# Depthwise convolution placed between the projection steps, adaLN modulation computed in two parts, token groups of 4, 4, 4, 4 and 3 tiles

**Profile.** How to read it: one execution, slowest core, us unless ns; L and a number is a source line. 1 busy time by engine, 2 the same in 40 slices (tenths; PEclk the granted TensorE clock), 3 DMA queues, 4 the chain that set the end, 5 groups by cost and what they waited for, 6 DMA issues and landing times.

```text
span 1123.8 us, 20260 instructions; the slowest of 8 cores (1113.7 to 1123.8 us)
## 1 busy us (share of the span) xinstructions
PE 889.0 (79%) x6980; PEld 503.1 (45%) x6980; DVE 697.8 (62%) x1054; ACT 592.8 (53%) x931; POOL 325.8 (29%) x339
## 2 busy tenths in 40 slices
PE   0142988997726545868789899999999999999994
PEld 0132644544413114767635455555555555555541
DVE  3141434343334567897739968787686686686776
ACT  2010356446513547878856575555555555555673
POOL 1300111000000030000000066566565565465674
PEclk9995999999968677999999899999999999999997
DMA  8999759323138240000094150510601502400123
GB/s 142 123 192 149 137 100 193 76 80 99 32 79 193 53 76 1 2 2 3 3 215 132 57 85 1 90 24 12 103 1 23 91 1 28 86 2 1 57 94 150
DMA packets 68261, 83.98 MB, mean 75 GB/s; under 512 B 6721, under 2 KB 55105, under 8 KB 68162
## 3 DMA queue, kind: packets, MB, share of 16 engines
q0 software_dynamic: 47136, 44.09, 25.6%
q1 hardware_dynamic: 21026, 38.60, 11.3%
HBM read 102.52 MB, written 8.39 MB: 99 GB/s over the span
## 4 chain that ended last, share of the span: by engine, by line
PE 54%; DVE 12%; DMA 11%; ACT 10%; issue 10%; SPq 2%; POOL 1%; DVEq 0%; ACTq 0%; POOLq 0%
PE psbig L606 12%; PE psbig L613 12%; PE psbig L627 12%; PE psbig L426 10%; DMA sb_wm<-w_mod 6%; PE psbig L574 3%; ACT sb_pT L691 3%; DVE sb_pT L865 2%; DMA sb_bst<-btab 2%; SPq L1051 2%; DMA sb_win<-w_in 2%; DVE sb_xm L936 1%; DMA sb_xt<-x 1%; PE psbig L504 1%; DVE sb_wout L885 1%
## 5 line engine op out<-in xcount | busy, mean ns | idle before, releaser
L1005 POOL TENSOR_TENSOR sb_vl<-sb_vl,sb_v 128x410 f32<-128x410 f32 (+1 forms) x110 | 120.8, 1098 | 242.1 <-DVE sb_vl L930 241.7
L627 PE MATMUL psbig<-sb_wdn,sb_hid 128*128 128x512 bf16 x704 | 167.5, 383 | 9.8 <-POOL sb_hid L1012 8.9
L606 PE MATMUL psbig<-sb_h2T,sb_wupg 128*128 128x412 bf16 (+1 forms) x880 | 172.2, 339 | 1.3 <-DVE sb_gl L927 1.2
L613 PE MATMUL psbig<-sb_h2T,sb_wupv 128*128 128x412 bf16 (+1 forms) x880 | 171.1, 337 | 0.0
L426 PE MATMUL psbig<-sb_hT,sb_win 128*128 128x512 bf16 (+2 forms) x704 | 138.5, 355 | 14.5 <-DMA sb_win<-w_in 11.4
L1012 POOL TENSOR_TENSOR sb_hid<-sb_sl,sb_vl 128x410 bf16<-128x410 f32 (+1 forms) x110 | 133.0, 1209 | 23.4 <-POOL sb_vl L1005 23.1
L726 ACT ACTIVATE sb_gl<-psbig,sb_fcb,sb_fcw 128x410 f32<-128x410 f32 (+1 forms) x110 | 75.9, 690 | 100.2 <-PE psbig L606 100.1
L606 PEld LDWEIGHTS psbig<-sb_h2T,sb_wupg 128*128 128x128 bf16 x880 | 86.2, 98 | 76.1 <-issue 3.8
L936 DVE TENSOR_TENSOR sb_xm<-psbig,sb_xm 128x1024 f32<-128x1024 f32 x96 | 116.0, 1215 | 6.6 <-PE psbig L627 6.4
L691 ACT ACTIVATE sb_pT<-psbig 128x896 bf16<-128x896 f32 (+1 forms) x136 | 111.3, 919 | 15.0 <-PE psbig L534 15.0
L613 PEld LDWEIGHTS psbig<-sb_h2T,sb_wupv 128*128 128x128 bf16 x880 | 86.0, 98 | 67.2 <-issue 0.2
(11 more groups left out here) (132 smaller groups left out, 1220.7 us busy)
## 6 DMA issues: line engine op xcount, KB each, us to landing
sb_wm<-w_mod POOLq DMA_DIRECT2D x24, 512.0 KB, 7.7
sb_xt<-x SPq DMA_DIRECT2D x19, 512.0 KB, 7.5
sb_xr<-x SPq DMA_DIRECT2D x16, 512.0 KB, 4.0
out<-sb_xm SPq DMA_DIRECT2D x16, 512.0 KB, 2.7
sb_u4b<-sb_uT SPq DMA_DIRECT2D x32, 135.0 KB, 3.0
sb_u4a<-sb_uT SPq DMA_DIRECT2D x32, 135.0 KB, 3.2
sb_wupg<-w_up POOLq DMA_DIRECT2D x4, 1024.0 KB, 11.1
sb_wupv<-w_up POOLq DMA_DIRECT2D x4, 1024.0 KB, 15.2
```

The lines of the kernel that those rows point to most:

```text
L606: mm = T.matmul(PS[bg][:, 0:no + 2], wupg[s][:, kc, i * 128:(i + 1) * 128], h2T[:, kc, o0:o0 + no + 2], start=(kc == 0), stop=(kc == 7))
L613: mm = T.matmul(PS[bg + 1][:, 0:no + 2], wupv[s][:, kc, i * 128:(i + 1) * 128], h2T[:, kc, o0:o0 + no + 2], start=(kc == 0), stop=(kc == 7))
L627: mm = T.matmul(PS[b0 + half][:, :], hid[:, i, t * 128:(t + 1) * 128], wdn[s][:, i, half * 512:(half + 1) * 512], start=(i == 0), stop=(i ...
L1005: G.tensor_tensor(vl[k][:, 0:no], vl[k][:, 0:no], v2[k][:, 0:no], ALU.add).then_inc(g_va, 1)
```

**Old kernel.**

| what | value |
|---|---|
| time, median of 3 runs | 1152.04 us (1127.41 to 1246.25) |
| the profiled execution | 1125.09 us, span of its slowest core 1123.8 us |
| busy over the span | PE 889.0, DVE 697.8, ACT 592.8, POOL 325.8 us |
| 28 to 56 us | PE busy 4.4, DMA engines' share 1.07, 123 GB/s |
| 56 to 84 us | PE busy 12.0, DMA share 1.09, 192 GB/s |
| 112 to 308 us (7 stretches of 28) | PE busy 172.7, ACT busy 100.1 |
| 308 to 448 us (5 stretches of 28) | PE busy 69.3, granted clock 0.67 to 0.80 |
| 448 to 560 us | PE busy 88.1, DVE 93.1, ACT 97.2, granted clock 1.00 |
| 616 to 1124 us | PE busy 481.6 of 508 |
| HBM read | 102.5 MB |

**Computes.**

```python
mod = (silu(c) @ w_mod + b_mod)                     # 6 x 1024: sh1, sc1, gt1, sh2, sc2, gt2
h  = rms_norm(x, g1) * (1 + sc1) + sh1              # hc for the 256 context tokens
q, k, v, a, g = split(h @ w_in)                     # each 512 wide; k, v of the context too
y_na = neighbourhood_attention(q, k, v, k_c, v_c)   # 8 heads of 64, window 8 x 16 + all context keys, bias
u    = a * sigmoid(g)
u    = depthwise_conv(u, conv_w, conv_b)            # width 31 along tokens
y_cv = silu(layer_norm(u, ln_g, ln_b))              # over the 512 channels
x = x + gt1 * (concat(y_na, y_cv) @ w_out)
h2 = rms_norm(x, g2) * (1 + sc2) + sh2
gate, val = split(depthwise_conv(h2 @ w_up))        # width 3, 2 x 2816 channels
x = x + gt2 * ((silu(gate) * val) @ w_down)
out = rms_norm(x, g_final)
```

**Modification.** The first third of w_mod (sh1, sc1) is now two transfers into one buffer `wmS`, with all of w_in queued right behind it; the modulation's remaining 16 blocks that are used move into the attention, one every 7 head-tiles. The convolution works in 5 blocks of 410 tokens; as soon as the group that completes a block's input has its `u`, the block's layout copy, its 4 matmul steps, its statistics and its 4 normalizing steps are put behind one projection step each, so only the last block and the context's projections are left at the end. The bias tables are 7 per head instead of 13, and their exponentials stand with the context's projections. PSUM is divided anew: 3 banks instead of 4 for the projections, 1 instead of 2 for the transposes, 2 instead of 3 pairs for the attention's scores. The square roots of ScalarE and reciprocals of VectorE in the norms become a power of -0.5 on GpSimd; sigmoid becomes tanh (with 0.5 folded into the convolution's weights); VectorE reads the convolution from PSUM instead of from a copy. The transfer of the first MLP weights and of w_out are issued at other points of the attention.

```diff
-GROUPS = [(0, 2), (2, 4), (6, 4), (10, 4), (14, 3), (17, 2)]
-GATES = (8, 9, 10, 11, 20, 21, 22, 23)
-CN = 512
-CBLOCKS = [(2048, 16)] + [(b * CN, CN) for b in range(4)]
+NTAB = 7
+GROUPS = [(0, 4), (4, 4), (8, 4), (12, 4), (16, 3)]
+MODS = (8, 9, 10, 11, 20, 21, 22, 23) + tuple(range(12, 20))
+NGATE = 8
+CN = 410
+CBLOCKS = [(0, 410), (410, 410), (820, 410), (1230, 410), (1640, 409)]
...
+def group_before(b):
+
+    return max(g for g in range(len(GROUPS)) if b in [p[0] for p in u_pieces(g)])
...
+    out = [("norm", 0), ("norm", 1), ("modS",), ("modA",), ("turn", 0), ("norm", 2), ("turn", 1), ("norm", 3), ("turn", 2), ("turn", 3)]
+    conv = []
+    for g in range(len(GROUPS) + 1):
+        nxt = front_tiles(g + 1) if g < len(GROUPS) else []
+        prep = [[("norm", nxt[0])]] if nxt else []
+            prep += [[("turn", i)] + [("norm", x) for x in nxt[j + 1:j + 2]]]
+        if g == len(GROUPS):
+            steps = [("kc", ch) for ch in range(4)] + [("vc", t) for t in range(2)]
+        else:
+            t0, ntl = GROUPS[g]
+            steps = [("k", g, ch) for ch in range(4)]
+            if nq_of(g):
+                steps += [("q", g, ch) for ch in range(4)] + [("u", g, ch) for ch in range(4)]
+            steps += [("v", t0 + j) for j in range(ntl)]
+        if g == len(GROUPS):
+            out += [("eload", h) for h in range(8)]
+        every = max(1, (len(steps) - 1) // max(1, len(prep)))
+        for k, step in enumerate(steps):
+            if prep and k % every == 0:
+                out += prep.pop(0)
+            out += [step]
+            if g < len(GROUPS) or not (conv and conv[0] and conv[0][0] == "convt"):
+                out += [x for x in conv[:1] if x]
+                conv = conv[1:]
+            if g == len(GROUPS):
+                out += [("eexp", 2 * k + i) for i in range(2) if k < 4]
+            if step == ("u", 0, 3):
+                out += [("w4",)]
+            if step[:1] == ("u",) and step[2] == 3:
+                for b in [b for b in range(NCB) if group_before(b) == g]:
+                    if ("convs", b - 1) in conv:
+                        conv.insert(conv.index(("convs", b - 1)), ("uload", b))
+                    else:
+                        conv = [("uload", b)] + conv + [None] * max(0, 4 - len(conv))
+                    conv += [("conv", b, c) for c in range(4)] + [("convs", b)] + [("convt", b, c) for c in range(4)]
+        for p in prep:
+            out += p
+    out += [x for x in conv if x]
+    out += [("modload", 0), ("modload", 1)]
+    mods = [("mod", k) for k in range(len(MODS))] + [("modB",)]
...
+        if n >= 6 and n % 7 == 6 and mods:
+            m = mods.pop(0)
+            out += [m] + ([("modload", m[1] + 2)] if m[0] == "mod" and m[1] + 2 < len(MODS) else [])
+        if n == 10:
+            out += [("wload",)]
+        if 48 <= n < 80:
+            out += [("wscale", n - 48)]
+        if n == 84:
+            out += [("load", 0)]
...
+            return (PS[1 + n % 3],) + (emptied(USES[n - 3]) if n >= 3 else (None, 0))
+
+        CBANK = (0, 4, 5, 7)
...
-            return ((0, 1), (2, 3), (6, 7))[n % 3]
+            return ((0, 1), (2, 3))[n % 2]
...
+                    for bank, ks in ((0, range(0, 6)), (5, range(6, 8))):
+                        q.wait_ge(d_ws[bank // 5], 16)
+                        for ch in range(16):
+                            for kc in ks:
+                                mm = T.matmul(PS[bank][:, ch * 2:ch * 2 + 2], wmS[:, kc, ch * 128:(ch + 1) * 128], ccb[:, kc, :],
+                                              start=(kc == ks[0]), stop=(kc == ks[-1]))
+                    mm.then_inc(p_ms, 1)
...
+                    n, bank = CBLOCKS[b][1], CBANK[c]
+                    q.wait_ge(v_mod, 2)
                     q.wait_ge(v_w4, 1)
-                    q.wait_ge(d_u4[b % 2], u4_landed(b))
-                    q.wait_ge(a_sqb, 4 * (b - 1) + c + 1)
+                    q.wait_ge(d_u4, 256 * (b + 1))
+                    if b >= 1:
+                        q.wait_ge(v_ln, tm_done(b - 1, c) - 1)
...
-                    q.wait_ge(a_ex, n - 2)
+                    q.wait_ge(a_ex, n - 1)
...
+                    A.activation(sg[ch % 2][:, 0:n], proj_bank(("gate", g, ch))[0][:, 0:n], AF.Tanh, scale=0.5).then_inc(a_sg, 1)
...
-                    A.activation(cv[:, c, 0:n], ps[:, 0:n], AF.Identity, bias=cbT[:, c:c + 1]).then_inc(a_cv, 1)
+                    q.wait_ge(p_s1, b)
+                    A.activation(cvb[:, c, 0:n], ps[:, 0:n], AF.Identity, bias=cbT[:, c:c + 1]).then_inc(a_cvb, 1)
                     q.wait_ge(p_s2, b)
                     A.activation(sqb[:, c, 0:n], ps[:, 0:n], AF.Square, bias=cbT[:, c:c + 1]).then_inc(a_sqb, 1)
...
+                    q.wait_ge(g_rsd, b + 1)
+                    q.wait_ge(a_sqb, 4 * b + c + 1)
+                    q.wait_ge(a_yc, 4 * b + c - 1)
+                    V.scalar_tensor_tensor(tm[c % 2][:, 0:n], PS[CBANK[c]][:, 0:n], cbT[:, c:c + 1], mean[:, 0:n],
+                                           ALU.add, ALU.subtract).then_inc(v_ln, 1)
+                    q.wait_ge(v_ln, tm_done(b, c) - 1)
+                    V.tensor_tensor(tm[c % 2][:, 0:n], tm[c % 2][:, 0:n], rsd[:, 0:n], ALU.mult).then_inc(v_ln, 1)
...
+            for i, (k0, k1) in enumerate(((0, 6), (6, 8))):
+                G.dma_start(out=wmS[:, k0:k1, :], in_=wmod_v[:, k0:k1, 0:2 * D]).then_inc(d_ws[i], 16)
+            for n0, n1, landed in ((512, 1024, d_wk), (0, 512, d_wq), (1536, 2560, d_wag), (1024, 1536, d_wv)):
+                G.dma_start(out=win[:, :, n0:n1], in_=win_v[:, :, n0:n1]).then_inc(landed, 16)
...
+                    G.tensor_scalar(rsd[:, 0:n], rsd[:, 0:n], EPS, None, ALU.add).then_inc(g_ve, 1)
+                    q.wait_ge(g_ve, b + 1)
+                    G.tensor_tensor(rsd[:, 0:n], rsd[:, 0:n], mhalf[:].broadcast_to([128, n]), ALU.pow).then_inc(g_rsd, 1)
...
+                elif kind == "modload":
                     k = step[1]
-                    h, t0, n = ETAB[k]
-                    q.wait_ge(a_etab, k)
-                    G.dma_start(out=bst[:, 0:n, :], in_=btab_d[:, h, t0:t0 + n, :]).then_inc(d_bst, 16)
+                    b = MODS[k]
+                    if k < 2:
+                        q.wait_ge(p_vc, 2)
+                    elif k - 2 < NGATE:
+                        q.wait_ge(p_row, k - 1)
+                    else:
+                        q.wait_ge(p_mod, k - 1 - NGATE)
+                    G.dma_start(out=wm[k % 2][:], in_=wmod_v[:, :, b * 256:(b + 1) * 256]).then_inc(d_wm[k % 2], 16)
...
+                elif kind == "uload":
                     b = step[1]
-                    tok0, n = CBLOCKS[b]
-                    if b == 0:
-                        q.wait_ge(v_init, 6)
-                        q.wait_ge(v_u, TOTAL["u"])
-                        q.wait_ge(v_A2, 1)
-                        q.wait_ge(p_mod, 24)
-                        q.wait_ge(p_vc, 2)
-                    q.wait_ge(p_cv, 4 * (b - 1))
+                    w = CBLOCKS[b][1] + 28
+                    q.wait_ge(p_ms, 1)
+                    q.wait_ge(v_u, NTH[("u", group_before(b), 3)])
+                    q.wait_ge(p_cv, 4 * b)
                     for j in range(4):
                         for sh in range(4):
-                            S.dma_start(out=u4[b % 2][32 * sh:32 * sh + 32, :, j, 0:n + 28],
-                                        in_=uT[32 * j:32 * j + 32, :, tok0 + sh:tok0 + sh + n + 28]).then_inc(d_u4[b % 2], 16)
+                            S.dma_start(out=u4[32 * sh:32 * sh + 32, :, j, 0:w],
+                                        in_=ub[b % 3][32 * j:32 * j + 32, :, sh:sh + w]).then_inc(d_u4, 16)
```

**After the run.** The kernel now needs 22.9% more time.

The kernel became slower: with the change 1382.5 to 1390.6 us against 1127.4 to 1129.8 before, a ratio of 1.229 (95% interval 1.220 to 1.238). The profiled execution took 1382.51 us, its slowest core 1381.5; before it was 1125.09 and 1123.8. (In some executions one die ran at a lower clock and took longer; they lift the plain median of the changed kernel to 1436.95 us and are left out of the ratios, and so is a run of 1459.8 us of the second experiment.)

What follows compares the result with a forecast made beforehand. It took transfers to bound the start and the order of steps the time up to 562 us. Attention ending near 455 instead of 562 gains 107: 1125 becomes 1018, plus 7 for waits, 1025 us (997 to 1063, 8 chances in 10).

Steps and rivals of the forecast that it cites:

- the sum up to the first score of the attention: Projections and interleaved convolution from 52 us: 213 us of TensorE work, 243 at share 0.88, then 15; attention starts near 310.
- a tail of 15: Last block's copy, convolution, normalization and the context, after the projections end at 295 us: some 15 us before the attention.
- 7 us for waits: Allowance for waits between the interleaved steps, added to 1018 us.
- The rival that was named: Coupled projections and convolution no denser, two score banks adding 0.7 us per exponential: near 1130 us; within 2% 0.03, slower 0.02.
- the front: Everything before the attention: projections with interleaved convolution, 243 us, then some 15; attention starts near 310 us instead of 430.
- the start: Before the first projection: bound by transfers of 4 MB w_mod and 1 MB w_in, 35 to 42 us; projection near 52.
- the end: The stage from 562 us on in the kernel before: not touched, keeps its 561 us.
- the attention: Attention stage: 17 modulation steps of about 1 us of TensorE and one score-bank pair less make 132 us about 145.

Runs made afterwards that it cites:

- the second experiment: The kernel before the change with only the LayerNorm's inverse root made a power on GpSimd, in the old order with blocks of 512 tokens: 1440.8 us against 1128.0.

**Why the prediction was wrong.**

**The main cause, which had no term in the sum.** The forecast was 1025 us (997 to 1063) and the kernel took 1382.5. The step that failed is the sum up to the first score of the attention: 213 us of TensorE's work at a busy share of 0.88, thus 243 us, and a tail of 15, so that the attention would start near 310 us. It started at 661. The change moved the LayerNorm's inverse square root from ScalarE and VectorE (a root of 0.64 us, with a table load of 1.28, and a reciprocal of 2.72 us for 410 columns) to a power on GpSimd, and that instruction takes 66.47 us for the same columns. Five of them are 330.7 us in which TensorE, VectorE and ScalarE stand nearly still. With the root put back on the two engines and all else of the change kept, the kernel took 1084.1 us, about 300 less; with the power alone put into the old kernel it took 1440.8 us, against 1128.0. That is shown from both sides. The description of the change names the power, but the sum holds TensorE's work alone, at TensorE's old density, and 7 us for waits; the operation was never priced on the engine it had moved to.

**How it could have been priced.** The profile of the kernel before has no power over many columns; its only one is on a single column, in the last norm (0.55 us), and what share of that is the power it can't show. What it does have is the MLP's addition and multiplication on GpSimd, 1.10 and 1.21 us each, and beside them a power looks cheap:

```profile
L1005 POOL TENSOR_TENSOR sb_vl<-sb_vl,sb_v 128x410 f32<-128x410 f32 (+1 forms) x110 | 120.8, 1098 | 242.1 <-DVE sb_vl L930 241.7
...
L1012 POOL TENSOR_TENSOR sb_hid<-sb_sl,sb_vl 128x410 bf16<-128x410 f32 (+1 forms) x110 | 133.0, 1209 | 23.4 <-POOL sb_vl L1005 23.1
```

The right conclusion was that no row bore on it: a duration missing from every row, 5 times over and in the chain of each block, was an unknown to widen the range with, not to leave at zero. The Trainium skill, GPSIMD Engine Reference, section 3.1, gives about 2.6 cycles per element for a two-input elementwise operation there at 1.2 GHz, which by estimate is 0.89 us for 410 columns. The multiplication put in the power's place, in the same form, took 0.87 us and agrees (the MLP's addition took 1.10); the power is 76 times that, so the page's rate, measured there on an addition, does not hold for this function.

**The rival that was named was the wrong one.** As the strongest way to a slower kernel the forecast named three projection banks and in-order queues that leave the front (all up to the first score) no denser, plus a slower attention, ending near 1130. Parts of it came true, as the next points show, but with the power removed the kernel was faster than before by 4.1% (ratio 0.959, 0.952 to 0.965), so they don't make the kernel slower. The in-order queues did matter, as what carried the power's cost to everyone.

**Right in time, not in path: the start.** The first projection was put near 52 us instead of 69, bound by the transfers of 4 MB of w_mod and 1 MB of w_in in 35 to 42 us (5 MB at the quoted 123 to 192 GB/s is 27 to 43). It came at 52.9 us. But w_in was not what it waited for: w_mod took 34.9 us, to 38.5, and behind it stood 14.3 us of modulation, normalization and transposes, step after step on four engines, for which the forecast gives no term. That the time came out within 1 us is in part luck.

**Right: the end.** The output projection and MLP were said to keep their 561 us, and took 560.

**Mis-sized: the front.** Even without the power the forecast would have failed: the kernel with the root put back took 1084.1 us, outside 997 to 1063, and gained 44 us where 100 were forecast. 243 us of projections and interleaved convolution and a tail of 15 were to bring the first score to 310 us. Without the power it came at 350 us on core 0 and 364 on core 6. Of TensorE's work the forecast took 138 us for the projections, one row of the profile before; the values' projections are a second row that it left out:

```profile
L426 PE MATMUL psbig<-sb_win,sb_hT 128*128 128x512 bf16 x168 | 38.4, 379 | 0.0
```

On core 0 the projections took 181 us instead of 138 and the statistics 10 instead of 7, but the convolution 34 instead of 50 and the transposes 11 instead of 18. So TensorE was busy 228 us where 213 were assumed: a near match by errors that partly cancel. Up to 289 us its density is about what was assumed (busy 199 of 238 us, 0.84 where 0.88 was taken). The tail was missed by more: from 289 to the first score at 350 it is 61 us and not 15, with TensorE busy 29 of them. Most of it is one wait behind another. These are lines of core 0's chain from the kernel with the root put back:

```profile
313.28 0.60 SPq L1113
314.04 3.88 DMA sb_bst<-btab
...
321.14 4.87 DMA sb_bst<-btab
...
327.12 5.53 DMA sb_bst<-btab
...
333.59 0.59 ACT sb_cvb L719
335.91 0.59 DVE sb_mean L887
...
350.44 0.81 PE psbig L579 x6
```

The chain of the tail begins with the normalization of the block before the last, behind whose steps on ScalarE the last projections' evictions stand (TensorE waits 5.9 us for one of them). The last block's layout copy is then 16 issues of about 0.6 us on SyncE (10.3 us); the bias tables queue up behind them; ScalarE waits for each table before its exponential; and the last block's eviction stands behind those exponentials in ScalarE's queue.

**Slightly mis-sized: the attention.** 132 us were to become 145, by 17 modulation steps of about 1 us of TensorE and one pair of score banks less. On core 0 of the kernel with the root put back it was 153 (350.4 to 503.5), in the changed kernel 160 (661.2 to 821.4). ScalarE's exponentials kept their length (903 ns), but in the changed kernel it waited 31 us for scores where it had waited 15 before. The steps that make the rows of gt1 and gt2 cost TensorE 0.9 to 1.9 us each, about as said, but one of them waited 6.8 us for its w_mod block, a transfer of 19.8 us, issued behind w_out's in the same queue; that wait was not in the sum. How much of the rest is the missing third pair of score banks was not tried. With 40 us in the front and 8 in the attention core 0 ended at 1064 us instead of 1018; the slowest core, 6, ended 21 us later still, 14 of them up to the first score.

**What to carry to other kernels.**

When a change moves a function to another engine, find a row with that very function at that width on that engine; a row with another function in the same form is no substitute, here 0.87 us against 66.5. If there is none, it is the largest risk in the forecast, and one small run of the instruction alone settles it. And a long "issue" in the chain of waits is to be laid beside the timeline of all engines: here it was the one instruction that everybody waited for.

**What the runs showed of the hardware that was not expected.**

- GpSimd's power with a constant exponent took 2.94 us for 16 columns, 17.59 for 103, 33.83 for 205, 66.47 for 410 and 81.96 for 512: 160 to 170 ns for each further column, the same on 32 partitions (65.56 us for 409 columns) as on 128.
- While the engines stood still behind it, the granted TensorE clock fell: 0.50 to 0.56 of full speed over the five stretches of 65 and 66 us, which is the 1.2 GHz level for about nine tenths of each of the first three and for all of the last.
- With the projections and the convolution interleaved and the power gone, the granted clock from 140 to 280 us was 0.91 or 0.92 on cores 0 to 5 (TensorE busy 116 to 119 of the 140 us) and 0.79 and 0.80 on cores 6 and 7 (129 and 132). In stretches of 10 us from 140 to 290 core 6 shows 0.81 of full speed in 9 of 15 and core 7 in 12, and neither is ever above 0.85, while cores 4 and 5 of the same die reach 1.00 with TensorE as busy. Here are cores 5 and 6 (length, then busy us and instructions of PE, weight loads, VectorE, ScalarE and GpSimd, granted clock, DMA share, GB/s):

```profile
230.00:240.00 10.00, 10.00 (x80) 4.87 (x79) 3.02 (x6) 5.39 (x9) 0.00 (x0) 1.00 0.01 2
...
230.00:240.00 10.00, 9.91 (x110) 4.32 (x112) 6.26 (x8) 4.68 (x9) 2.28 (x4) 0.81 0.18 54
```

  The first score came at 364 and 363 us on cores 6 and 7, at 350 to 358 on the others. The Trainium skill, TensorE: Matmul & The Clock Gate, the note on the peak-current limiter in part 1, states that a whole die goes to 13/16 of the clock once three of its cores run dense matmuls. The value agrees, 13/16 is 0.81; the whole die does not in this run, where it was two of its four cores.
- Such a lower clock is not special to the new order. Over whole runs the cores with a mean granted clock of 0.92 to 0.93, where others had 0.94 to 0.95, were 6 and 7 in one run of that kernel, 0 and 1 in another, 0 to 3 with 6 and 7 in a third and none in the fourth, which was the fastest (1078.5 us). Two runs of the kernel before, of 1133.6 and 1133.8 us, show 0.92 on cores 2 and 3 and on cores 2 to 5, against 0.93 to 0.94 on the others; four without it took 1123.8 to 1128.0, and one of 1154.4 us shows 0.90 on all four cores of one die. It always took whole pairs (0 and 1, 2 and 3, 4 and 5, 6 and 7); what decides which stays open.
